# Token tiles of a hybrid layer: the convolution two slots behind its projection, the output projection in the next tile's first slots, and y gathered ahead

## The chip, the cores and the metric

The kernel runs on all 8 cores of one Trainium2 chip. Each core works on its own 2048 of the 16,384 tokens, with its own engines and DMA queues, and nothing is exchanged between cores. The metric is the device time in microseconds (us) of the slowest core, the median of repeated executions.

Engines are named as the profile names them: PE is the matmul engine (TensorE), DVE is VectorE, ACT is ScalarE, POOL is GpSimd, and SP only issues DMAs and waits. POOL issues DMAs on a queue of its own (q0, software) and SP on another (q1, hardware).

## What is computed

One layer of a decoder trunk, in float32 with bf16 matmuls inside:

```
x = LN(x)
h = x @ w_in + b_in                           # 1024 -> 2560: a_val, a_gate, b_gate, c_gate, v (512 each)
a = silu(LN(causal_dwconv31(a_val * sigmoid(a_gate))))
s = b_gate * causal_dwconv3(c_gate * v)
x = LN1(alpha * x + [a, s] @ w_out + b_out)
r = alpha * x + MoE(x)                        # 4 groups of 4 experts: top 1 group, top 2 experts in it
x = LN2(r + sigmoid(r @ w_pg + b_pg) * (p @ w_pp))
```

Each expert is silu(x w_gate) * (x w_up), 1024 -> 256, times its weight, and then w_down, 256 -> 1024.

## The kernel before

One program per core goes through three parts. Each engine has its own list of work (`pe_1`, `act_1`, `dve_1`, `pool_1`, `sp_1` for part 1, `_m` for part 2, `_l` for part 3) and runs it in order; engines wait for each other by semaphores. The order within a list is written by hand.

**Part 1, tiles and slots.** The 2048 tokens are four tiles of 512, each of four row tiles of 128. For each tile `tt` there are eight slots `sl`. In slot `sl` PE projects one slab of columns (`proj`, L350): two banks of 128 columns in slots 0 to 3 (a_val and a_gate), three in slots 4 to 7 (the short convolution's group). DVE combines them: `glu` (L622) in slots 0 to 3, `short` (L654 to L670) in slots 4 to 7. The output of `glu` is regrouped by SP with four small DMAs per slot (L1014) into G, from which PE computes the 31-tap convolution as matmuls (`conv`, L373); before the change that is done in slots 4 to 7, four slots behind its projection.

The rest of a tile's work lies in the next tiles. In tile `tt + 1`: statistics of the convolution's output (`ystat`) and its normalization (`ynorm`) in slot 0, its transposes (`ctr`, L383) and the activation (`swish`) in slot 1, the output projection (`outp`, L394, one call per row tile) in slots 2 to 4, with the residual, its statistics and the LayerNorm on DVE (`resid` L687 to L696, `norm` L701 and L703). In slots 4 to 7 the result is split into a high bf16 part `hib` (`hicast`, L546, ACT) and a remainder `lob` (`low`, L710, DVE); both are transposed by PE (`split`) and copied out by ACT (L555), and give the router's logits (`logits`). In tile `tt + 2` the choice of experts and of slots in the experts' buffers follows: `choose_a` (slot 0, L716 to L750), `choose_b` (slot 1), `choose_c` (slot 2, ends with `dst`, L802), all chains of small DVE operations that wait for each other, with two small groups of PE matmuls between them (`rank`, `rank_over`). Then POOL scatters each row tile of `hib` to its slots in memory (`scatter`: three indirect DMAs per row tile, L922, L925, L929). `hib` has four buffers, so `hicast(tt, j)` waits for the scatter of row tile `j` of the tile before.

There are thus six rounds of the tile loop, the last two with no projection. SP also loads x, stores the LayerNorm output (L1038), fills the experts' buffers in memory with zeros (L1028), and POOL copies expert weights to bf16 in memory every second slot (L1282; `COPIED`, `weights_in`). PE's outputs rotate over six banks: a job waits until the sixth job before it has been read.

**Part 2, experts.** SP loads the scattered rows (L1321), PE transposes them, and runs 16 experts (L1143, L1164). The weights of the experts in `COPIED` come from the bf16 copy by SP's queue; those of the others are converted on the way from float32, by POOL's queue (L1267, L1274).

**Part 3, the end.** For each of 16 row tiles `g` the two experts' sum is gathered from memory by an indirect DMA of POOL (L1634) into a ring `yr` of eight buffers. The engines' lists are software-pipelined by a step `t`: in step `t` POOL gathers `g = t`; DVE adds alpha times the LayerNorm output, loaded by SP (L1662), for `g = t` (L1598, below "r"), does the gate's product (L1609) for `t - 3`, the sum (L1615) for `t - 4` and the last scale (L1624) for `t - 7`; POOL adds the last bias (L1651) for `t - 7`; SP stores row tile `t - 8` (L1667). POOL's list in a step is gather, three tiny operations for `t - 5`, and the add.

## Time and profile before

| | us |
|---|---|
| median of 3 executions | 984.22 |
| lowest and highest | 980.85 and 985.22 |
| the profiled execution, its own time | 985.06 |
| its span, slowest core (core 1) | 983.4 |
| spans of the eight cores | 943.6 to 983.4 |
| busy in the span: PE, DVE, ACT, POOL | 625.9, 462.1, 304.1, 205.2 |

The span runs from the first to the last instruction of a core. All times below are microseconds from the span's start, on core 1. Busy shares are averages over parts with different limits, so they bound nothing by themselves: they are to be read part by part.

### The profile page before, as it was taken

To read this page: it belongs to the slowest core of one execution; us is meant where nothing else is said; L and a number is where in the kernel's file an instruction comes from. 1 tells how busy PE (TensorE), PEld (TensorE's weight loads), DVE (VectorE), ACT (ScalarE), POOL (GpSimd) and SP (SyncE) were. 2 spreads that over 40 slices of the span, in tenths; PEclk is the share of its full clock that TensorE was granted. 3 is DMA by queue.
4 is the path that set the end of the run, shared out by engine and by line. 5 is a ranking of instruction groups with operands and counts; after the bars stand their busy time and mean duration, and the time that the engine had idled before them with its cause. 6 is when DMAs were issued, how large, how long until landed. Compare 5 with 4: busy or idle time off the path is not lost.

```text
span 983.4 us, 13139 instructions; the slowest of 8 cores (943.6 to 983.4 us)
## 1 busy us (share of the span) xinstructions
PE 625.9 (64%) x3969; PEld 320.4 (33%) x3969; DVE 462.1 (47%) x936; ACT 304.1 (31%) x422; POOL 205.2 (21%) x285
## 2 busy tenths in 40 slices
PE   0545679994879769678230169975889396545670
PEld 0222344462335434343120135443344142112220
DVE  0556445974578346867625023321334243423463
ACT  1511135243413530342220123222121256334362
POOL 1323002201043003311331300000000203223257
PEclk9977779997998979798655579987989789677695
DMA  8793995996066966598483659499784843243222
GB/s 172 154 169 69 248 275 95 205 121 186 11 132 89 144 126 111 93 121 178 110 175 93 116 157 265 126 279 213 210 284 111 253 161 89 82 129 109 84 98 115
DMA packets 49744, 146.52 MB, mean 149 GB/s; under 512 B 14974, under 2 KB 17550, under 8 KB 48790
## 3 DMA queue, kind: packets, MB, share of 16 engines
q1 hardware_dynamic: 40774, 96.84, 34.0%
q0 software_dynamic: 8896, 48.78, 30.3%
q8 instruction: 36, 0.59, 0.3%
q14 instruction: 38, 0.31, 0.1%
HBM read 139.56 MB, written 60.53 MB: 203 GB/s over the span
## 4 chain that ended last, share of the span: by engine, by line
PE 34%; DMA 24%; DVE 16%; issue 10%; ACT 6%; POOL 5%; SPq 4%; DVEq 1%; POOLq 1%; ACTq 0%
PE pb L350 11%; DMA arena<-y_spill,dst_i 7%; PE pb L1143 6%; DMA arena<-xslot_spill 5%; PE pb L1164 5%; DMA xslot_spill<-arena,dst_i 4%; PE pb L373 3%; DMA arena<-arena 3%; POOL arena L1651 2%; PE pb L1533 2%; DMA pps<-pp 2%; DVE arena L687 2%; DMA arena<-cw_spill 2%; DVE arena L691 1%; DMA arena<-rows 1%
## 5 line engine op out<-in xcount | busy, mean ns | idle before, releaser
L350 PE MATMUL pb<-arena 128*128 128x512 bf16 x640 | 164.9, 419 | 43.7 <-DVE arena L622 20.7
L350 PEld LDWEIGHTS pb<-arena 128*128 128x128 bf16 x640 | 65.3, 105 | 131.9 <-issue 76.2
L1143 PE MATMUL pb<-arena 128*128 128x416 bf16 x512 | 94.8, 344 | 0.0
L1533 PE MATMUL pb<-arena 128*128 128x512 bf16 x256 | 73.9, 440 | 0.0
L1230 DVE TENSOR_TENSOR arena<-pb,arena 128x416 f32<-128x416 f32 x32 | 18.9, 590 | 107.9 <-DMA arena<-cw_spill 61.0
L1598 DVE SCALAR_TENSOR_TENSOR arena<-arena 128x1024 f32<-128x1024 f32 x16 | 19.6, 1225 | 99.6 <-DMA arena<-y_spill,dst_i 93.9
L1164 PE MATMUL pb<-arena 128*128 128x512 bf16 (+1 forms) x256 | 63.3, 402 | 2.1 <-DVE arena L1208 2.0
L1143 PEld LDWEIGHTS pb<-arena 128*128 128x128 bf16 x512 | 50.4, 99 | 42.5 <-issue 3.7
L394 PE MATMUL pb<-arena 128*128 128x512 bf16 x256 | 62.1, 386 | 1.7 <-DVE t L764 1.7
L1540 PE MATMUL pb<-arena 128*128 128x512 bf16 x64 | 23.9, 463 | 57.5 <-DVE arena L1609 57.5
L1651 POOL TENSOR_TENSOR arena<-arena 128x1024 f32<-128x1024 f32 x16 | 39.3, 2461 | 79.5 <-DVE arena L1624 79.2
L510 ACT ACTIVATE arena<-pb,pps 128x512 f32<-128x512 f32 x32 | 21.9, 685 | 105.9 <-PE pb L350 101.4
L373 PE MATMUL pb<-arena 128*128 128x128 bf16 x576 | 45.2, 225 | 4.3 <-DVE arena L670 3.2
L622 DVE SCALAR_TENSOR_TENSOR arena<-pb,pps,arena 128x512 bf16<-128x512 f32 x16 | 12.0, 749 | 68.8 <-ACT arena L510 53.5
L1119 PE MATMUL pb<-idb,arena 128*128 128x128 bf16 x192 | 18.7, 256 | 40.0 <-DMA arena<-xslot_spill 32.5
L546 ACT CAST arena<-arena 128x1024 bf16<-128x1024 f32 x16 | 16.9, 1053 | 88.4 <-DMA xslot_spill<-arena,dst_i 78.9
L1175 ACT COPY arena<-pb 128x1024 bf16<-128x1024 bf16 x24 | 24.3, 1012 | 56.8 <-PE pb L1119 56.8
L710 DVE TENSOR_TENSOR arena<-arena 128x1024 bf16<-128x1024 f32 x16 | 19.5, 1221 | 43.7 <-ACT arena L546 43.7
L1533 PEld LDWEIGHTS pb<-arena 128*128 128x128 bf16 x256 | 27.8, 111 | 37.5 <-issue 18.9
L555 ACT COPY arena<-pb 128x1024 bf16<-128x1024 bf16 x32 | 31.3, 1019 | 25.3 <-PE pb L402 17.6
L1634 POOL DMA_INDIRECT arena<-y_spill,dst_i x16 | 16.1, 1006 | 110.1 <-PE pb L1508 106.6
L402 PE MATMUL pb<-idb,arena 128*128 128x128 bf16 x128 | 12.2, 252 | 39.6 <-ACT arena L546 24.4
(237 smaller groups left out, 1088.6 us busy)
## 6 DMA issues: line engine op xcount, KB each, us to landing
we_spill<-w_e POOLq DMA_DIRECT2D x13, 1536.0 KB, 20.3
arena<-we_spill SPq DMA_DIRECT2D x39, 512.0 KB, 12.9
arena<-xs SPq DMA_DIRECT2D x32, 512.0 KB, 17.1
y_spill<-arena SPq DMA_DIRECT2D x24, 512.0 KB, 11.1
x_spill<-arena SPq DMA_DIRECT2D x16, 512.0 KB, 7.5
arena<-x_spill SPq DMA_DIRECT2D x16, 512.0 KB, 5.4
out<-arena SPq DMA_DIRECT2D x16, 512.0 KB, 2.8
xslot_spill<-arena SPq DMA_DIRECT2D x1, 6144.0 KB, 39.9
```

Of the source, the lines that this page charges most:

```text
L350: i_ = pe.matmul(b[:, :], slab[sl][:, dc, k * 128:(k + 1) * 128], xnT[:, dc, :], start=dc == 0, stop=dc == 7)
L373: pe.matmul(o, G[:, blk, j:j + 128], Tm[:, blk, j, :], start=j == 0, stop=False)
L394: pe.matmul(b[:, :], catT[:, c, j * 128:(j + 1) * 128], wo[:, c, hs], start=c == 0, stop=False)
L510: a.activation(sgv[:, n % 2, :], bank_of["p", tt, sl, 1][:], f, bias=ppc(col)).then_inc(s["act"], up("act", ("emptied", ("p", tt, sl, 1))))
L555: a.copy(dst, bank_of[k, tt, j][:].bitcast(BF16).rearrange("p (c t) -> p c t", c=8)).then_inc(s["act"], up("act", ("emptied", (k, tt, j))))
L687: done(v.scalar_tensor_tensor(r1, r1, mv_in[:, g, 0:1], bc_ag, ALU.subtract, ALU.mult))
L1143: i_ = pe.matmul(banks[k][:, 0:WN], wgu[:, n % 5, u, dc, fc * 128:(fc + 1) * 128], xT[:, gi % 2, dc, cols], start=dc == 0, stop=dc == 7)
L1164: i_ = pe.matmul(banks[half_of[x_, h]][0:m, :], hid[:, n2 % 6, fc, off:off + m], wdn[:, n2 % 8, fc, h * 512:(h + 1) * 512], start=k == 0, ...
L1175: a.copy(xT[:, gi % 2, :, o:o + 128], banks[7][:].bitcast(BF16).rearrange("p (c t) -> p c t", c=8)).then_inc(s["act"], up("act", ("xT", x_)))
L1533: pe.matmul(bg[:, :], rT[:, k, dc, :], wpg[:, dc, hs], start=dc == 0, stop=False)
L1540: i_ = pe.matmul(banks[6 + h][:, :], pT[:, k, kc, :], wpp[:, kc, hs], start=kc == 0, stop=kc == 1)
L1651: q.tensor_tensor(ob[:, g % 3, :], ob[:, g % 3, :], bc_b2, ALU.add).then_inc(s["pool"], up("pool", ("ob", g)))
```

## The change

The same operations are done; their order and distances change.

- Part 1: `conv` moves from slots 4 to 7 to slots 2 to 5, two slots behind its projection. `ystat` moves to slot 6 and `ynorm` and `ctr` to slot 7 of the same tile. In the next tile `swish` opens slot 0 and `outp` with `resid` has one row tile in each of slots 0 to 3; `norm` is in slots 1 to 4, `hicast` and `low` in slots 2 to 5, `split` and `logits` in slots 3 to 5, `choose_a` in slot 6, `choose_b` in slot 7. `choose_c` and all scatters follow in slot 0 of the tile after that, the four scatters of rows first and the eight of weights behind them. The loop has five rounds in place of six.
- The four loads of the residual's rows move from slot 0 to slot 6 of the tile before; `ident` and `pps` are loaded ahead of x, and DVE computes the statistics of x before it waits for them; slab 2 of w_in is issued a little later, the loads of tile 1's x are spread over slots 0 to 3, the tables' loads go to slot 4, the zero fill from slot 5 to slot 6.
- Expert 3 is no longer copied to bf16 ahead; it is loaded straight from float32 by POOL's queue after the last scatters. The copies start at slot 0 of tile 1. The loads of experts 0, 1, 2 are issued in slots 0, 4, 5 of round 4 in place of 0, 1, 5.
- Part 3: the ring `yr` has ten buffers; step 0 gathers row tiles 0, 1 and 2, and step `t` gathers `t + 2`.

The core of the diff. Added and kept lines of each engine's loop; lines that are only removed stand in the kernel above, and the list `jobs`, ACT's loop and the buffer indices (`g % 8` to `g % 10`) change in the same sense.

```diff
-COPIED = tuple(range(3, 16))
+COPIED = tuple(range(4, 16))
...
+            for tt in range(5):
+                cur, prv = tt < 4, tt >= 1
                 for sl in range(8):
...
                     if cur:
                         proj(tt, sl)
...
+                    if prv and sl < 4:
+                        outp(tt - 1, sl)
+                    if cur and 2 <= sl <= 5:
+                        conv(tt, sl - 2)
                     if prv and sl == 3:
...
+                        split(tt - 1, 0)
+                    if prv and sl == 4:
+                        split(tt - 1, 1)
+                        logits(tt - 1, 0)
+                        split(tt - 1, 2)
+                        logits(tt - 1, 1)
+                    if prv and sl == 5:
+                        split(tt - 1, 3)
+                        logits(tt - 1, 2)
+                        logits(tt - 1, 3)
+                    if cur and sl == 7:
+                        if tt < 3:
+                            xtr(tt + 1, range(8))
+                        if prv:
+                            rank(tt - 1)
+                        ctr(tt)
+                    if sl == 0 and tt >= 2:
                         rank_over(tt - 2)
+            rank(3)
+            rank_over(3)
...
+            for j in range(4):
+                xstat(0, j)
             v.wait_ge(s["ld_pps"], at("ld_pps", 0))
             v.tensor_copy(idb[:], idf[:]).then_inc(s["dve"], up("dve", "idb"))
-            for j in range(4):
-                xstat(0, j)
...
+            for tt in range(5):
+                cur, prv = tt < 4, tt >= 1
                 for sl in range(8):
...
                     if cur and sl < 4:
                         glu(tt, sl)
                         if tt == 0 and sl == 0:
                             v.wait_ge(s["ld_dw"], at("ld_dw", 0))
                         if tt == 0:
                             taps(sl)
...
+                    if prv and sl < 4:
+                        resid(tt - 1, sl)
+                    if cur and sl < 4 and tt < 3:
+                        xstat(tt + 1, sl)
+                    if tt == 0 and sl == 7:
...
+                    if prv and sl == 0 and tt >= 2:
                         choose_c(tt - 2)
...
+                    if prv and 1 <= sl <= 4:
+                        norm(tt - 1, sl - 1)
+                    if prv and 2 <= sl <= 5:
+                        low(tt - 1, sl - 2)
+                    if cur and sl == 6:
+                        ystat(tt)
+                        v.wait_ge(s["pe"], at("pe", ("cv", tt, 3)))
+                        if tt < 3:
+                            v.tensor_copy(G[:, :, 0:8], G[:, :, 128:136]).then_inc(s["dve"], up("dve", ("gh", tt + 1)))
                     if prv and sl == 6:
...
+                        choose_a(tt - 1)
                     if cur and sl >= 4:
                         short(tt, sl - 4)
+                    if prv and sl == 7:
+                        choose_b(tt - 1)
+            choose_c(3)
...
-            slab_load(2)
             q.wait_ge(s["dve"], at("dve", "c0"))
             q.wait_ge(s["dve"], at("dve", "mvh"))
             power("rsh", mv_in[0:32, 16, 1:2], rs_in[0:32, 16:17], m=32)
             shift("nbh", mv_in[0:32, 16, 0:1], rs_in[0:32, 16:17], nb_in[0:32, 16:17], m=32)
+            slab_load(2)
             for j in range(4):
...
+            for tt in range(5):
+                cur, prv = tt < 4, tt >= 1
                 for sl in range(8):
...
+                    if prv and sl < 4:
+                        g = (tt - 1) * 4 + sl
+                        q.wait_ge(s["dve"], at("dve", ("mv1", g)))
+                        power(("rs1", g), mv1[:, g, 1:2], rs1[:, g:g + 1])
                     if cur and tt < 3 and sl < 4:
                         rsx(tt + 1, sl)
...
+                    if cur and sl == 6:
+                        q.wait_ge(s["dve"], at("dve", ("mvy", tt)))
+                        power(("rsy", tt), mvy[:, :, 1], rsy[:], 4)
+                        shift(("nby", tt), mvy[:, :, 0], rsy[:], nby[:], 4)
+                    if tt >= 2 and sl == 0:
+                        for j in range(4):
+                            scatter(tt - 2, j)
+                        for j in range(4):
+                            scatter_w(tt - 2, j)
                     weights_in(q, tt, sl)
+            for j in range(4):
+                scatter(3, j)
+            for j in range(4):
+                scatter_w(3, j)
...
+            sp.dma_start(out=idf[:], in_=ident).then_inc(s["ld_pps"], up("ld_pps", None, 16))
+            sp.dma_start(out=pps[:], in_=pp).then_inc(s["ld_pps"], up("ld_pps", 0, 16))
             sp.dma_start(out=xth, in_=xs[0:HALO, :]).then_inc(s["ld_xh"], up("ld_xh", 0, 16))
             for j in range(4):
                 xs_load(0, j)
-            sp.dma_start(out=idf[:], in_=ident).then_inc(s["ld_pps"], up("ld_pps", None, 16))
-            sp.dma_start(out=pps[:], in_=pp).then_inc(s["ld_pps"], up("ld_pps", 0, 16))
...
+                    if tt == 0 and sl < 4:
+                        if sl == 0:
+                            for j in range(4):
+                                sp.wait_ge(s["act"], at("act", ("xcb", 0, j)))
+                        xs_load(1, sl)
...
+                    if prv and 1 <= sl <= 4:
+                        j = sl - 1
+                        sp.wait_ge(s["dve"], at("dve", ("x1", tt - 1, j)))
+                        g = (tt - 1) * 4 + j
+                        sp.dma_start(out=x1_dram[g * 128:(g + 1) * 128, :], in_=R[:, j, :]).then_inc(
+                            s["st_x1%d" % j], up("st_x1%d" % j, tt - 1, 16))
+                    if tt == 0 and sl == 6:
                         sp.wait_ge(s["dve"], at("dve", "zero"))
...
+                    if cur and sl == 6:
+                        for j in range(4):
+                            if tt:
+                                sp.wait_ge(s["st_x1%d" % j], at("st_x1%d" % j, tt - 1))
+                                sp.wait_ge(s["dve"], at("dve", ("lob", tt - 1, j)))
+                            else:
+                                sp.wait_ge(s["dve"], at("dve", "rows2"))
+                            sp.dma_start(out=R[:, j, :], in_=rows_of(xs, tt * 4 + j, HALO)).then_inc(
+                                s["ld_r%d" % j], up("ld_r%d" % j, tt, 16))
...
-            k = (tt * 8 + sl - 6) // 2
-            if (tt, sl) >= (0, 6) and sl % 2 == 0 and k < len(COPIED):
+            k = (tt * 8 + sl - 8) // 2
+            if tt >= 1 and sl % 2 == 0 and k < len(COPIED):
...
-            n = {(4, 0): 0, (4, 1): 1, (4, 5): 2}.get((tt, sl))
+            n = {(4, 0): 0, (4, 4): 1, (4, 5): 2}.get((tt, sl))
...
-                if g < 16:
-                    if g >= 8:
-                        q.wait_ge(s["act"], at("act", ("on", g - 8)))
-                    q.indirect_dma_start(out=yr[:, g % 8, :], out_offset=None, in_=y_dram[:, :],
+                for g in range(3) if t == 0 else (t + 2,):
+                    if g >= 16:
+                        continue
+                    if g >= 10:
+                        q.wait_ge(s["act"], at("act", ("on", g - 10)))
+                    q.indirect_dma_start(out=yr[:, g % 10, :], out_offset=None, in_=y_dram[:, :],
                                          in_offset=bass.IndirectOffsetOnAxis(ap=dst_i[:, g, 0:1], axis=0)).then_inc(
-                        s["ld_yr%d" % (g % 8)], up("ld_yr%d" % (g % 8), g, 16))
+                        s["ld_yr%d" % (g % 10)], up("ld_yr%d" % (g % 10), g, 16))
```

## Rows read from the trace of the kernel before

**Rows 1.** Busy time per stretch (columns: length, engines, PEclk, DMA share, GB/s).

```profile
152.00:233.00 81.00, 74.59 (x564) 40.26 (x562) 57.07 (x97) 36.40 (x46) 15.54 (x32) 0.98 0.84 163
233.00:342.00 109.00, 83.07 (x588) 43.89 (x588) 70.32 (x166) 37.08 (x49) 26.48 (x45) 0.87 0.56 94
342.00:434.00 92.00, 73.22 (x506) 38.40 (x506) 61.35 (x145) 24.68 (x33) 17.98 (x23) 0.89 0.71 115
434.00:574.00 140.00, 42.61 (x337) 26.21 (x335) 60.57 (x189) 27.66 (x36) 39.47 (x49) 0.59 0.66 139
574.00:770.00 196.00, 166.28 (x924) 86.14 (x921) 61.76 (x105) 50.87 (x76) 1.07 (x2) 0.92 0.75 208
804.00:939.00 135.00, 79.27 (x355) 31.16 (x353) 47.69 (x72) 58.69 (x86) 40.56 (x51) 0.79 0.33 102
```

**Rows 2.** Timeline of DVE, part 3 (start, length, line, [idle before <-releaser]).

```profile
804.56 1.22 DVE L1598 SCALAR_TENSOR_TENSOR arena<-arena 128x1024 f32<-128x1024 f32 x1
...
853.88 1.23 DVE L1598 SCALAR_TENSOR_TENSOR arena<-arena 128x1024 f32<-128x1024 f32 x1 [10.25 <-DMA arena<-y_spill,dst_i]
...
857.73 1.22 DVE L1624 TENSOR_TENSOR arena<-arena 128x1024 f32<-128x1024 f32 x1
869.06 1.22 DVE L1598 SCALAR_TENSOR_TENSOR arena<-arena 128x1024 f32<-128x1024 f32 x1 [10.11 <-DMA arena<-y_spill,dst_i]
...
938.83 1.22 DVE L1598 SCALAR_TENSOR_TENSOR arena<-arena 128x1024 f32<-128x1024 f32 x1 [7.82 <-DMA arena<-y_spill,dst_i]
```

**Rows 3.** Timeline of POOL in part 3, the gather inside the same step.

```profile
861.59 1.04 POOL L1634 DMA_INDIRECT arena<-y_spill,dst_i  x1 [0.15 <-issue]
```

**Rows 4.** Timeline of DVE, part 1: tile 3's begin, choose_a's end, last short.

```profile
342.54 0.75 DVE L622 SCALAR_TENSOR_TENSOR arena<-pb,pps,arena 128x512 bf16<-128x512 f32 x1 [7.98 <-ACT arena L510]
...
351.91 0.45 DVE L750 TENSOR_REDUCE b_<-tb 128x12 f32<-128x288 f32 x1
...
433.59 0.75 DVE L670 SCALAR_TENSOR_TENSOR arena<-pb,pps,arena 128x512 bf16<-128x512 f32 x1 [0.24 <-DVE arena L666]
```

**Rows 5.** Timeline of PE: the first expert's first matmuls.

```profile
574.13 7.90 PE L1143 MATMUL pb<-arena 128*128 128x416 bf16 x32
```

**Rows 6.** Timeline of POOL: load of experts 0, 1; last tile's scatter.

```profile
440.59 1.16 POOL L1267 DMA_DIRECT2D arena<-w_e  x2 [0.31 <-issue]
...
535.67 1.01 POOL L922 DMA_INDIRECT xslot_spill<-arena,dst_i  x1 [32.92 <-DVE ftot L887]
```

**Rows 7.** The chain that ended last, in order of time (start, length, what).

```profile
469.64 10.59 DMA xslot_spill<-arena,dst_i
```

**Rows 8.** Timeline of DVE, start: the cast that waits for pps.

```profile
23.75 0.23 DVE L812 CAST idb<-idf 128x128 bf16<-128x128 f32 x1 [18.59 <-DMA pps<-pp]
```

**Rows 9.** Timeline of SP's queue: the issue of the zero fill.

```profile
95.58 26.83 SPq L1028 DMA_DIRECT2D xslot_spill<-arena  x1
```

**Rows 10.** Timeline of PE, part 3: the same matmuls in successive row tiles.

```profile
796.80 1.89 PE L1533 MATMUL pb<-arena 128*128 128x512 bf16 x8
...
802.52 1.89 PE L1533 MATMUL pb<-arena 128*128 128x512 bf16 x8
```

**Rows 11.** Timeline of SP's queue in part 3: the load of row tile 11.

```profile
861.94 0.39 SPq L1662 DMA_DIRECT2D arena<-x_spill  x1
```

**Rows 12.** Its issue line's loads: time from issue to landing.

```profile
DMA to landing us min/median/max: 3.9/5.4/10.4
```

**Rows 13.** Timelines of POOL and DVE near the end: the two adds at once.

```profile
960.06 3.19 POOL L1651 TENSOR_TENSOR arena<-arena 128x1024 f32<-128x1024 f32 x1
...
961.34 4.13 DVE L1624 TENSOR_TENSOR arena<-arena 128x1024 f32<-128x1024 f32 x2
```

**Rows 14.** Page, part 5: POOL's last add as a group.

```profile
L1651 POOL TENSOR_TENSOR arena<-arena 128x1024 f32<-128x1024 f32 x16 | 39.3, 2461 | 79.5 <-DVE arena L1624 79.2
```

**Rows 15.** Regroup transfers (L1014), issue to landing: tiles 0 and 3, slot 0.

```profile
DMA to landing us min/median/max: 26.0/26.6/27.2
...
DMA to landing us min/median/max: 18.3/18.5/18.9
```

207 lines of the change are left out of this document (58 added, 149 removed).

## The prediction

> **What bounds the kernel now.** I read the spans of the cores first, then the busy time per stretch, then the timeline of each engine where a stretch is much longer than its busiest engine, and last the chain of waits. The stretches [rows 1] show three kinds of part. In the experts' part (574 to 770) PE is busy 166 of 196 us: the change hardly touches it. In tiles 1 to 3 (81, 109 and 92 us) PE is busy 73 to 83 and DVE 57 to 70, so both are near the bound, and tile 2, which adds the choices, has 26 us in which PE waits. In the tail (434 to 574) and in part 3 (804 to 939) no engine is busy even 60% of the time: these are chains.
>
> Part 3 is the clearest. From 804.56 to 938.83 DVE takes ten row tiles, 13.4 us each, and before most of them it is idle for 8 to 10 us for the gather of y [rows 2]. The ring of dependences is: r at 853.88, DVE's step ends at 858.95 (5.1 us), POOL's add takes 2.46 [rows 14], only then does POOL's list come to the next gather, at 861.59 [rows 3], and r of it starts at 869.06: 7.5 us after the issue [rows 2]. Sum 15.2, later 13 to 14. Nothing else in the step is as long.
>
> In part 1 two things wait: PE for the chain of choices (choose_a runs from 343.3 to 352.4, 9.1 us, and stands ahead of everything else of DVE in slots 0 and 1 [rows 4]), and ACT's `hicast` for the scatter of the tile before: 10.6 us in the chain [rows 7]. The tail runs from the last `short`, which ends at 434.3 [rows 4], to the experts' first matmul at 574.13 [rows 5]: 139.8 us. The last scatter starts at 535.67 [rows 6]; from there to 574.13 are 38.5 us, the same in both kernels.
>
> **Part 3, the gathers.** Issued two steps earlier (three in flight at the start), the gather's 7.5 us are hidden if the step P obeys 3P >= 5.1 + 2.5 + 7.5, so P >= 5.0. What is late next? PE at full clock takes 5.7 per row tile (796.80 to 802.52) [rows 10]. The load of the LayerNorm output is issued only after the store of an earlier tile, 861.94 for row tile 11, that is two steps ahead [rows 11], and lands in 5.4 [rows 12]: 861.94 + 5.4 - 853.88 = 13.5 over two steps, P >= 6.7. And DVE and POOL get in each other's way: with both adds at once POOL's took 3.19 and two of DVE's 4.13 in place of 2.4 [rows 13]. If the three DVE operations that read two SBUF tiles (1.23, 1.22 and 1.22) and POOL's 2.46 and about 1 of its tiny ones exclude each other, P >= 7.1. DMA traffic per step is the same, so its share of 0.33 at 13.5 [rows 1] becomes 0.56 at 8, and landings get longer. I take P = 8.0; the ends are 6.7 and 10. Ten steps: 134.3 - 80 = 54 saved (34 to 67). The drain after 938.83 keeps its form and costs the same.
>
> The Trainium skill (SBUF — State Buffer, "Who interferes with whom") says that a VectorE instruction with two SBUF inputs and a GpSimd instruction that reads SBUF block each other for the whole instruction. The lengthened adds [rows 13] agree with it. By this rule alone the step would be 7.1, and the part would save 63.
>
> **The start and tile 0.** DVE waited 18.6 us for ident and pps before any statistics [rows 8]. Their loads stood behind x in SP's queue, so x was nearly complete by then; now three of the four row tiles' statistics can be done while the fourth lands. That brings 5 (0 to 9), and all of POOL's slab loads follow it. Against it: the loads of tile 1's x come one per slot behind each regroup and in front of DVE's next `glu`, and tile 0's first regroup took 27 us [rows 15], so slot 1 waits for it where slot 2 did. Against it too: the residual's rows, now needed in slot 0 of tile 1, are queued behind the zero fill, which holds SP for 26.8 [rows 9]. For it: `conv` in slots 2 and 3 fills time in which PE waits. I take -10 for start and tile 0 together (-20 to +10).
>
> **Tiles 1 to 3.** DVE's work per tile is unchanged in tiles 2 and 3: 70.3 busy in tile 2, and about 80 with the gaps between chained operations (choose_a's 33 operations alone take 9.1) . PE's 83 at a clock of 0.87 [rows 1] is near 75 at full clock. So the floor is 80. The loads per slot are uneven: slot 6 holds ystat, choose_a and short (16 us of DVE, 5 of PE), slots 3 to 5 more than 11 of PE and 6 to 10 of DVE; and at the tile's end DVE waits for transposes, their copies and the first projection, some 6 us beyond what choose_b covers. Tile 2: 109 becomes 90 (80 to 109): -19. Tile 1 now holds its own choose_a and choose_b: 81 becomes 88 (80 to 96): +7. Tile 3, up to the last short, gives choose_b to the tail and has no statistics of x: 92 becomes 78 (70 to 92): -14. Twelve indirect DMAs stand in POOL's list ahead of the next rs1, 14.7 us at 1.23 a piece, about what DVE needs to come back to it. The regroups must now land within two slots, some 19 us; in tile 3 the first took 18.3 to 18.9 beside a copy [rows 15]: just enough.
>
> **The tail.** After the last short DVE has 60.6 busy [rows 1] less ystat and choose_a(2), which are now done: about 58 with its gaps, and some 11 of waits for rs1 behind the scatters and for the split's round trip: dst(3) at about 69. With the 38.5 behind it, 107. But POOL's DMA queue is in order: experts 0 and 1, issued at 440.6 [rows 6], held back the scatter of 469.64 until 480.2 [rows 7], so an expert takes 19.8. Now experts 0, 1 and 2 are issued at about 31, 42 and 42 after the last short and end at 91 or later, and the last scatter, issued at 69, lands behind them: about +14. I take 121 (107 to 135): -19. Expert 3's load, 19.8 us beside the first rows' loads, has until the fourth expert and is hidden; without that cover it costs 19.8.
>
> **Sum.** -10 + 7 - 19 - 14 - 19 - 54 = -109. The profiled execution took 985.06, so 876; the median shown is 0.8 below it, which changes nothing.
>
> **Rivals.**
> 1. *The parts overlap less than I draw* (0.18). Part 1 is bound by DVE's one list; choose_a in slot 6 still stands in front of two shorts and the next tile's transposes. Then tiles and tail give only what the tail's earlier start gives, -10, start and tile 0 nothing: 985 - 54 - 10 = 921. For it: DVE's gaps [rows 4]. Against it: 26 us of PE's waiting in tile 2.
> 2. *Part 3's step is held by the shared access of DVE and POOL and by slower landings* (0.12). The rule named above, at its worst: each POOL operation, the gather's issue too, waits for a DVE operation of 1.2 and delays the next one, some three times a step: P = 7.1 + 3.6 = 10.7, saving 27: 903.
> 3. *Larger* (0.08): tiles at the floor of 80, 80 and 70, the tail at 107, P = 6.7, the start -20: 985 - 20 - 1 - 29 - 22 - 33 - 67 = 813. All at once is unlikely; 813 to 846 is this case.
> 4. *Slower* (0.04): the regroup decides. `conv` and the `glu` two slots on wait for it. If it lands in L beside copies, a tile's two successive pairs of slots take L + 2 each in place of 19. In tile 0 L was 27 [rows 15]: 2 x 10 x 3 tiles = +60, and 936. It turns the whole change slower from L = 35, where 2 x 18 x 3 = 108 eats the 109.
> 5. *Nothing* (0.02): the gather's wait is replaced by an equal one in part 3, the x1 load say, and part 1 gives nothing. Against it: that load is two steps ahead already.
>
> **How the numbers follow.** My forecast has 0.56, with its own range 846 to 905. The likeliest time is 876. Rivals 1 and 2 end at 921 and 903 and set the upper end, 925; the lower end, 846, leaves out rival 3. Outside are 0.08 below and about 0.1 above. Within 0.5% (5 us, about what a measurement of this kernel can tell from no change): rival 5 alone, 0.02. Slower: 0.04. Faster: 0.94.
>
> **What would show it.** In part 3 the distance between two r's is near 8 and DVE's wait for the gather is gone; PE's granted clock is higher; POOL's adds average over 2.6. If the idle time before r is now put to the x1 load, the two-step loop binds. In part 1 tile 2 takes 90, tile 1 more than 81, ACT's wait for scatters shrinks, and the last scatter lands long after its issue, behind three experts. The tail is near 121. I am wrong if the regroups land later than 19 and DVE or PE names them, if the residual's rows hold tile 1, or if the experts' part is longer than 196 because its first rows and expert 3 collide.

## The result, and the profile of the changed kernel

The changed kernel takes 932.06 us (median of 4 runs, 926.12 to 944.32) against 984.72 for the kernel before on the same chip (980.85 to 989.04): ratio 0.944, 95% interval 0.937 to 0.952. The forecast was 876 with 846 to 925, so the sign was right and 53 of 109 us came. In some executions the cores of one die take some per cent longer at a lower granted clock: the ratios leave these out, while medians and ranges hold them. The profiled execution took 926.12, with a span of 924.5 where the one of before had 983.4.

Below are busy times per stretch of the changed kernel. Tiles start at their first `glu`; the last short convolution ends tile 3. The columns are those of [rows 1].

```profile
0.00:139.60 139.60, 72.14 (x561) 41.53 (x561) 67.69 (x123) 43.30 (x65) 31.22 (x53) 0.87 0.75 178
139.60:241.40 101.80, 86.65 (x584) 47.94 (x584) 68.53 (x153) 37.65 (x48) 17.75 (x32) 0.85 0.72 133
241.40:356.80 115.40, 87.02 (x590) 48.23 (x589) 70.25 (x166) 37.53 (x48) 28.83 (x44) 0.82 0.61 106
356.80:458.90 102.10, 75.35 (x529) 40.80 (x528) 60.56 (x129) 23.22 (x31) 22.11 (x28) 0.82 0.69 119
458.90:582.40 123.50, 34.88 (x281) 20.90 (x280) 50.76 (x150) 19.84 (x26) 38.82 (x48) 0.60 0.62 129
582.40:778.00 195.60, 165.62 (x923) 85.77 (x920) 62.23 (x105) 50.93 (x76) 1.07 (x2) 0.92 0.70 208
788.50:880.70 92.20, 83.39 (x443) 36.37 (x443) 63.48 (x81) 69.64 (x101) 59.23 (x50) 0.91 0.55 191
```

The differences, cut at the same events in both traces: start and tile 0 151.2 to 139.6 (-12), tile 1 82 to 102 (+20), tile 2 109 to 115 (+6), tile 3 92 to 102 (+10), tail 140 to 123 (-16), experts' matmuls to the first r 208 to 206 (-2), first to last r 157 to 92 (-65), the drain -1. Together -59, the difference of the spans. Part 3 gives more than the whole gain. Tiles 1 to 3, where the forecast put -26, lost 36. PE's granted clock went the same two ways: in tiles 1 to 3 it fell from 0.98, 0.87 and 0.89 [rows 1] to 0.85, 0.82 and 0.82, in part 3 it rose from 0.79 to 0.91.

**Part 3.** The timeline of DVE, to be set against [rows 2]: the r's are 7.1 us apart (ten steps from 809.5 to 880.67), where before they were 13.4 apart. In these steps none waits for the gather any more; some wait for the load of x1.

```profile
836.91 1.73 DVE L1594 SCALAR_TENSOR_TENSOR arena<-arena 128x1024 f32<-128x1024 f32 x1 [2.77 <-DMA arena<-x_spill]
842.55 1.22 DVE L1594 SCALAR_TENSOR_TENSOR arena<-arena 128x1024 f32<-128x1024 f32 x1
851.97 1.23 DVE L1594 SCALAR_TENSOR_TENSOR arena<-arena 128x1024 f32<-128x1024 f32 x1 [3.37 <-DMA arena<-x_spill]
864.82 3.22 DVE L1594 SCALAR_TENSOR_TENSOR arena<-arena 128x1024 f32<-128x1024 f32 x1 [0.36 <-DMA arena<-x_spill]
```

One step of POOL there. From this addition to the next are 7.0 us, and POOL is busy 6.5 of them (0.75 in two lines left out); over the ten steps it is busy 56 of 71. Its operations are as long as they happen to meet one of DVE's: the gather's issue, here 1.83, took 1.04 before [rows 3], the addition takes 2.34 or 3.37.

```profile
842.63 3.37 POOL L1648 TENSOR_TENSOR arena<-arena 128x1024 f32<-128x1024 f32 x1
846.18 1.83 POOL L1631 DMA_INDIRECT arena<-y_spill,dst_i  x1 [0.18 <-issue]
848.80 0.57 POOL L1640 TENSOR_TENSOR arena<-arena,half 128x1 f32<-128x1 f32 x1
849.67 2.34 POOL L1648 TENSOR_TENSOR arena<-arena 128x1024 f32<-128x1024 f32 x1
```

**Tiles 1 to 3.** The timeline of PE at the three waits that matter: the convolution of channel block 3 waits for the tile's last regroup. In tiles 1 to 3 of the trace of before there is no such wait.

```profile
202.34 1.12 PE L373 MATMUL pb<-arena 128*128 128x128 bf16 x9 [5.86 <-DMA arena<-arena]
317.01 1.12 PE L373 MATMUL pb<-arena 128*128 128x128 bf16 x9 [13.67 <-DMA arena<-arena]
431.27 1.12 PE L373 MATMUL pb<-arena 128*128 128x128 bf16 x9 [19.30 <-DMA arena<-arena]
```

What stood beside it in tile 3: SP's queue with a store of x1 and, 2.8 us behind it, the last regroup's four DMAs (in this kernel L1014 is the store and L993 the regroup); POOL's with the experts' copies; and the chain, in which the regroup is the longest piece.

```profile
384.82 0.33 SPq L1014 DMA_DIRECT2D x_spill<-arena  x1
387.57 2.48 SPq L993 DMA_DIRECT2D arena<-arena  x4
```

```profile
381.84 0.58 POOL L1278 DMA_DIRECT2D we_spill<-w_e  x1
385.11 0.61 POOL L1278 DMA_DIRECT2D we_spill<-w_e  x1
393.79 0.58 POOL L1278 DMA_DIRECT2D we_spill<-w_e  x1
```

```profile
389.47 41.55 DMA arena<-arena
431.27 1.12 PE pb L373 x9
```

Two copies are under way or queued when the regroup is issued, and a third follows 6 us later. (A copy lands in 21 us, the median of twelve; these three in 33, the time in the queue counted.) They come so close together because the first, in slot 0 of POOL's list, stands behind that slot's twelve scatters, the last of which is issued 23 us into the tile: the copies of slots 0, 2 and 4 then go out within 12 us. In tile 2, also with scatters, it is 19 us, and in tile 1, where there are none yet, 31; PE's waits fall in the same order, 19.3, 13.7 and 5.9. The regroup takes 41.6 us and not 18 [rows 15]; in the kernel before their median was 2.0 (L1014 there, issue to landing):

```profile
DMA to landing us min/median/max: 1.9/2.0/27.2
```

The wait passes on: `ystat`, which waits for the convolution's last eviction, is the head of DVE's slot 6, in front of choose_a and all four shorts.

```profile
437.27 2.47 DVE L681 BATCH_NORM_STATS2 sty<-arena 128x6 f32<-128x512 f32 x4 [21.65 <-ACT arena L525]
```

**Start.** DVE's wait for ident and pps [rows 8] is gone and the first `glu` comes at 43.1 where it was 47.8; then DVE waits for tile 1's x, whose load stands behind the first regroup:

```profile
43.11 0.75 DVE L626 SCALAR_TENSOR_TENSOR arena<-pb,pps,arena 128x512 bf16<-128x512 f32 x1 [8.50 <-ACT arena L510]
70.01 0.69 DVE L615 BATCH_NORM_STATS2 stx<-arena 128x6 f32<-128x512 f32 x1 [20.51 <-DMA arena<-xs]
```

### The profile page after: what moved, and what is told of

Read it like the earlier page. It is cut to its first block, busy times and chain, and to the rows that moved or that the text cites. A ratio compares the mean times of both kernels' runs of the same rounds, so it can differ in the third digit from the quotient of the medians.

```text
span 924.5 us, 13135 instructions; the slowest of 8 cores (898.7 to 924.5 us)
## 1 busy us (share of the span) xinstructions
PE 621.3 (67%) x3969; PEld 327.6 (35%) x3969; DVE 469.2 (51%) x936; ACT 303.5 (33%) x422; POOL 237.0 (26%) x287
## 3 DMA queue, kind: packets, MB, share of 16 engines
q0 software_dynamic: 9264, 48.78, 32.3%
## 4 chain that ended last, share of the span: by engine, by line
PE 31%; DMA 29%; DVE 13%; issue 10%; POOL 8%; ACT 4%; SPq 3%; DVEq 1%; POOLq 1%; ACTq 0%
DMA arena<-arena 12%; PE pb L1139 6%; DMA arena<-xs 6%; DMA arena<-xslot_spill 6%; PE pb L1160 5%; PE pb L350 4%; DMA y_spill<-arena 4%; PE pb L1529 3%; PE pb L394 2%; POOL arena L1648 2%; SPq L993 2%; PE pb L373 2%; PE pb L1115 1%; POOL cw_spill L921 1%; POOL cw_spill L925 1%
## 5 line engine op out<-in xcount | busy, mean ns | idle before, releaser
L350 PE MATMUL pb<-arena 128*128 128x512 bf16 x640 | 162.8, 415 | 13.0 <-ACT arena L498 3.4
L350 PEld LDWEIGHTS pb<-arena 128*128 128x128 bf16 x640 | 65.3, 105 | 99.2 <-issue 41.6
L373 PE MATMUL pb<-arena 128*128 128x128 bf16 x576 | 50.5, 242 | 61.3 <-DMA arena<-arena 38.8
L1226 DVE TENSOR_TENSOR arena<-pb,arena 128x416 f32<-128x416 f32 x32 | 18.9, 591 | 100.8 <-DMA arena<-cw_spill 56.1
L1139 PEld LDWEIGHTS pb<-arena 128*128 128x128 bf16 x512 | 50.3, 99 | 42.9 <-issue 4.2
L1529 PE MATMUL pb<-arena 128*128 128x512 bf16 x256 | 65.3, 401 | 0.0
L373 PEld LDWEIGHTS pb<-arena 128*128 128x128 bf16 x576 | 38.5, 108 | 68.7 <-issue 64.1
L394 PE MATMUL pb<-arena 128*128 128x512 bf16 x256 | 60.6, 380 | 2.5 <-DVE t L769 2.1
L1631 POOL DMA_INDIRECT arena<-y_spill,dst_i x16 | 21.3, 1332 | 110.5 <-DMA y_spill<-arena 107.2
L492 ACT ACTIVATE arena<-arena,nb_in,rs_in 128x1024 bf16<-128x1024 f32 x16 | 19.8, 1240 | 76.2 <-POOL nb_in L895 65.4
L886 POOL TENSOR_TENSOR rs<-mv,eps 128x1 f32<-128x1 f32 x16 | 4.8, 299 | 151.5 <-DVE mv L700 91.4
L1648 POOL TENSOR_TENSOR arena<-arena 128x1024 f32<-128x1024 f32 x16 | 42.1, 2639 | 4.1 <-DVE arena L1620 3.2
L1115 PE MATMUL pb<-idb,arena 128*128 128x128 bf16 x192 | 18.2, 251 | 33.8 <-DMA arena<-xslot_spill 23.8
L1160 PEld LDWEIGHTS pb<-arena 128*128 128x128 bf16 (+1 forms) x256 | 25.2, 102 | 43.8 <-issue 20.0
L1189 ACT ACTIVATE arena<-pb 128x416 f32<-128x416 f32 x32 | 16.6, 518 | 62.5 <-PE pb L1139 40.5
L1529 PEld LDWEIGHTS pb<-arena 128*128 128x128 bf16 x256 | 25.4, 102 | 29.7 <-issue 5.2
```

The lines of the kernel that those rows point to most:

```text
L350: i_ = pe.matmul(b[:, :], slab[sl][:, dc, k * 128:(k + 1) * 128], xnT[:, dc, :], start=dc == 0, stop=dc == 7)
L373: pe.matmul(o, G[:, blk, j:j + 128], Tm[:, blk, j, :], start=j == 0, stop=False)
L394: pe.matmul(b[:, :], catT[:, c, j * 128:(j + 1) * 128], wo[:, c, hs], start=c == 0, stop=False)
L1115: i_ = pe.transpose(b[:, dc * 128:(dc + 1) * 128], xr[:, i % 4, dc * 128:(dc + 1) * 128], idb[:])
L1139: i_ = pe.matmul(banks[k][:, 0:WN], wgu[:, n % 5, u, dc, fc * 128:(fc + 1) * 128], xT[:, gi % 2, dc, cols], start=dc == 0, stop=dc == 7)
L1160: i_ = pe.matmul(banks[half_of[x_, h]][0:m, :], hid[:, n2 % 6, fc, off:off + m], wdn[:, n2 % 8, fc, h * 512:(h + 1) * 512], start=k == 0, ...
```

## Experiments

Every ratio is to the kernel before on the same chip, with its 95% interval; times differ by 1 to 2% from chip to chip. For 7 and 12 the ratio is that of the medians, of executions of 869.0 to 895.2 and of 934.5 to 961.6 us. The table holds what the profiled execution of each shows on its slowest core (us; "regroup" is the sum of PE's waits for regroups in tiles 1 to 3, "copy" the median landing of a copy in the page's issues, "step" the last ten steps of part 3).

| kernel | ratio | tile 0 ends | tiles 1, 2, 3 | tail | regroup | copy | step |
|---|---|---|---|---|---|---|---|
| before | 1 | 151 | 82, 109, 92 | 140 | 0 | | 13.4 |
| changed | 0.944 (0.937-0.952) | 140 | 102, 115, 102 | 123 | 38.8 | 21 | 7.1 |
| 1 | 0.941 (0.936-0.946) | 152 | 88, 120, 90 | 144 | 0 | 21 | 7.0 |
| 2 | 1.007 (1.000-1.014) | 143 | 105, 117, 104 | 126 | 41.6 | 22 | 13.1 |
| 3 | 0.914 (0.908-0.919) | 143 | 92, 102, 91 | 132 | 0 | 57 | 7.2 |
| 4 | 0.932 (0.927-0.937) | 132 | 102, 119, 105 | 126 | 46.6 | 23 | 7.2 |
| 5 | 0.911 (0.906-0.916) | 130 | 94, 100, 90 | 127 | 0 | 49 | 7.1 |
| 6 | 0.959 (0.951-0.967) | 153 | 82, 120, 105 | 142 | 0 | 46 | 7.0 |
| 7 | 0.901 (of medians) | 132 | 93, 99, 91 | 125 | 0 | 48 | 6.4 |
| 8 | 0.906 (0.899-0.912) | 132 | 92, 99, 88 | 125 | 0 | 47 | 6.5 |
| 9 | 0.888 (0.882-0.894) | 132 | 93, 101, 90 | 133 | 0 | 53 | 6.4 |
| 10 | 1.017 (1.009-1.024) | 141 | 112, 137, 119 | 156 | 39.0 | 73 | 7.0 |
| 11 | 0.948 (0.940-0.955) | 146 | 92, 116, 105 | 136 | 24.8 | 21 | 7.3 |
| 12 | 0.952 (of medians) | 145 | 94, 117, 107 | 129 | 28.9 | 21 | 7.5 |
| 13 | 0.935 (0.924-0.946) | 143 | 103, 116, 90 | 132 | 20.1 | 21 | 7.0 |
| 14 | 0.967 (0.959-0.976) | 152 | 106, 120, 110 | 135 | 17.2 | 23 | 7.2 |
| 15 | 0.936 (0.928-0.943) | 144 | 92, 116, 98 | 124 | 0 | 32 | 7.0 |
| 16 | 0.917 (0.913-0.922) | 135 | 92, 116, 88 | 127 | 14.5 | 29 | 7.1 |
| 17 | 0.953 (0.950-0.957) | 136 | 92, 123, 110 | 130 | 29.0 | 33 | 7.1 |
| 18 | 0.896 (0.891-0.900) | 127 | 94, 100, 91 | 130 | 9.1 | 50 | 6.4 |

Of 8 the marks are those of core 0, of 15 those of core 1.

**1. The gathers alone**

```diff
 (the kernel before, with the ring of ten)
-                g = t
-                if g < 16:
+                for g in range(3) if t == 0 else (t + 2,):
```

> The kernel before with the gathers of y issued two steps earlier and nothing else changed. Theory A (part 3 gives the whole gain, part 1 nets nothing): the row tiles of part 3 come every 7.1 us in place of 13.4, 63 us saved, 985 becomes 922, at or below the changed kernel's 932. Rival B (part 3 was shortened partly by what part 1 leaves it, or part 1 gives a third of the gain): 945 or more.

0.941: the gathers alone are as fast as the whole change.

**2. The change without its gathers**

```diff
-                for g in range(3) if t == 0 else (t + 2,):
+                for g in (t,):
```

> The changed kernel with each gather of y back in its own step (ring still of ten); part 1 as changed. Theory A: 932 + 63 = 995, not faster than the kernel before: slower by up to 1%. Rival B (part 1 gives a gain of its own): 960 to 975. In the trace the wait of r for the gather is back, 8 to 10 us a step.

1.007, and r waits for the gather again, 13.1 us a step. The two halves confirm each other: the new order of part 1, as made, gives nothing.

**3. Copies in six column blocks**

```diff
-                q.dma_start(out=we_dram[ORD[n]], in_=w_e[ORD[n]]).then_inc(
+                q.dma_start(out=we_dram[ORD[n]].rearrange("p (c f) -> c p f", c=6),
+                            in_=w_e[ORD[n]].rearrange("p (c f) -> c p f", c=6)).then_inc(
```

> The changed kernel with each expert's copy (DRAM to DRAM) described as six column blocks, so that a packet is a sixth as long; same bytes. Theory C (the last regroup of a tile is late because its small packets take turns with the copies' long ones on the DMA engines): the three waits of PE for the last regroup, 38.8 us in all, fall below 15, and the time falls by 15 to 30, to about 910. Rival D (the regroup waits for bandwidth, or for the x1 store ahead of it, whatever the packets): no change, or slower, if more packets cost more.

The waits for regroups in tiles 1 to 3 are gone, tiles 1 to 3 together are 35 us shorter, and the kernel takes 0.914. It isn't that the copies leave the DMA engines more time: from 141 to 500 us POOL's queue has 51.8% of it, in the changed kernel 47.0%. The issues of the page, with the time to landing at the end: a copy takes 57 us where it took 21, and a store of x1 12 where it took 27.

```profile
we_spill<-w_e POOLq DMA_DIRECT2D x12, 1536.0 KB, 56.9
x_spill<-arena SPq DMA_DIRECT2D x16, 512.0 KB, 12.2
```

**4. Tile 1's x loaded ahead of the first regroup**

```diff
+            for j in range(4):
+                sp.wait_ge(s["act"], at("act", ("xcb", 0, j)))
+                xs_load(1, j)
 (and the same loads taken out of slots 0 to 3)
```

> The changed kernel with the loads of tile 1's x back ahead of the first regroup, as in the kernel before. Theory E (the 20.5 us in which DVE waits for x of tile 1 ahead of the second glu is part of what the start costs): the wait goes, the first glu of tile 1 starts 5 to 15 us earlier than 139.6, 920 to 927. Rival F (the slab loads bound tile 0 and the wait only moves to them): no change within 3 us.

DVE's wait is gone and tile 1 begins at 131.7, 8 us earlier. 0.932 against 0.944; the intervals touch, so the gain in time is likely and not shown by itself. Some of it is waited for later: at the regroups 46.6 us in place of 38.8.

**5. The edits of 3 and 4 together**

> The changed kernel with both edits of the runs before: copies in six column blocks, and tile 1's x loaded ahead of the first regroup. If the two costs are independent: 0.9135 - 0.008 = 0.905 of the kernel before, tile 0 ends at 132 in place of 140 to 143, and the tiles stay at 92, 102 and 88. If what the start gives is waited for elsewhere (the regroups of tile 0 and 1 or the copies): 0.91 or more.

0.911; tile 0 ends at 130, 13 us earlier than in 3, and the tiles stay short. The ratio is 0.003 below that of 3, well inside the intervals: what the start gains in the trace isn't shown in the time.

**6. The old order with short copy rows** (the edit of 3 on top of 1)

> The kernel before (its old order of part 1) with the gathers two steps earlier and the copies in six column blocks. Theory C (the short packets help because the regroups are now needed within two slots): the old order, which waits 5 us for regroups, gains little from them: 0.935 to 0.945, and the changed order is worth about 0.03 once its regroups are in time. Rival G (short packets help everything, and the new order is worth nothing): 0.91 to 0.92.

0.959: worse than without them (1). The longer copies hold the scatters behind them in POOL's DMA queue, and the old order's `hicast` waits for those, 64.6 us in tiles 1 to 3 where it was 44.0 in 1; it was never short of regroups. So with short rows in both the new order is worth about 4.5% (3 against 6), but part of that is that it bears slow copies: against the old order in its better form (3 against 1) it is 2.7%.

**7. The last addition of part 3 on DVE**

```diff
 (on top of 5; the addition leaves POOL's list)
+                    v.wait_ge(s["dve"], at("dve", ("og", g)))
+                    v.tensor_tensor(ob[:, g % 3, :], ob[:, g % 3, :], bc_b2, ALU.add).then_inc(
+                        s["dve"], up("dve", ("ob", g)))
```

> As the kernel with both edits (short copy packets, x loaded ahead), and in part 3 the last addition of a row tile done by DVE behind its product, not by POOL. Theory H (the step of 7.1 us in part 3 is POOL's list, 6.4 busy of 7.0, its small operations and gather issues stretched by DVE's): POOL's busy time per step falls to about 2, DVE's rises to 6.3, the step becomes 6.4 to 6.8, and the end of part 3 is 1 to 3 us shorter: 6 to 12 us in all. Rival I (PE's 6.6 of 7 or the x1 load holds the step): the step stays at 7.0 to 7.2.

Step 6.4, and 6.31 in steady state (POOL busy 2.5 us of it, DVE 6.1), as theory H has it; by rival I it would have stayed at 7.0 to 7.2. The ratio, 0.901 against 0.911 (5), doesn't show a gain in time with these executions.

**8. The load of x1 one step ahead, four buffers**

```diff
-                g = t
-                if g < 16:
-                    if g >= 3:
-                        sp.wait_ge(s["dve"], at("dve", ("r", g - 3)))
+                for g in range(2) if t == 0 else (t + 1,):
+                    if g >= 16:
+                        continue
+                    if g >= 4:
+                        sp.wait_ge(s["dve"], at("dve", ("r", g - 4)))
```

> As the kernel with both edits, and in part 3 the load of the LayerNorm output goes one step ahead in SP's list, with four buffers in place of three. Theory H: the waits of r for this load, 1.3 to 4.1 us at five places, go, but POOL's list still takes about 7: step 6.9 to 7.1, gain under 3 us. Rival J (the load behind the store of an earlier tile is what holds the step): step 6.5 or less, 6 to 8 us gained.

Step 6.5, so the load behind the store was a bound of its own, which I had expected less of. In the time, 0.906 against 0.911 (5), the gain isn't shown. With the wait gone POOL comes round every 6.82 us in steady state, and DVE is busy 38.06 of 39 us. In 9 DVE has the addition to do as well and yet goes round in 6.31: what is left here is the two engines' shared access. The timeline of POOL (core 0):

```profile
798.18 1.84 POOL L1630 DMA_INDIRECT arena<-y_spill,dst_i  x1 [0.18 <-issue]
805.00 1.82 POOL L1630 DMA_INDIRECT arena<-y_spill,dst_i  x1 [0.18 <-issue]
811.81 1.84 POOL L1630 DMA_INDIRECT arena<-y_spill,dst_i  x1 [0.17 <-issue]
```

**9. The edits of 3, 4, 7 and 8 together**

> The kernel with short copy packets and x loaded ahead, and both edits of part 3: the last addition on DVE and the load of the LayerNorm output one step ahead. Each alone gave a step of 6.4 to 6.5 us in place of 7.1. If PE's 5.7 to 6.1 per row tile, or DVE's 6.3, is next: step 6.3 (3 us less than with one edit), ratio to the kernel before 0.89 to 0.90. If both edits only took away the same wait and DVE's list now binds at 6.4: as with one.

0.888, clearly faster than both kernels. That it is the fastest of all isn't shown: 18, at 0.896, took 878.9 to 886.9 us where this took 881.5 to 886.4, and one execution of 7 took 869.0. DVE's list is the step, 6.31 in steady state, with nothing waited for. It was that in 7 already, so on top of 7 the earlier load adds nothing to the step; the timeline of DVE:

```profile
805.37 1.22 DVE L1593 SCALAR_TENSOR_TENSOR arena<-arena 128x1024 f32<-128x1024 f32 x1
811.68 1.22 DVE L1593 SCALAR_TENSOR_TENSOR arena<-arena 128x1024 f32<-128x1024 f32 x1
817.99 1.22 DVE L1593 SCALAR_TENSOR_TENSOR arena<-arena 128x1024 f32<-128x1024 f32 x1
```

**10. Copies in two column blocks** (as 3, `c=2`)

> The changed kernel with each copy described as two column blocks (packets half as long), in place of one or six. Theory C (a regroup's small packets take turns with the copies' packets, so its landing is proportional to their length): about half of the gain of six blocks: PE's waits for the last regroup at 15 to 25 us in place of 38.8, ratio 0.925 to 0.935. If it is as good as six, a threshold, not proportion; if it gives nothing, the landing isn't set by packet length.

This missed wholly, 1.017: PE's waits are 39.0 us in all, now at six places, and all three tiles are longer than in the changed kernel. POOL's queue has 33,264 packets in this run and in 3, against 9,264 in the changed kernel, but they aren't the same packets. The pages sort them by size (changed kernel, 3, 10):

```profile
DMA packets 49680, 144.95 MB, mean 157 GB/s; under 512 B 14958, under 2 KB 17534, under 8 KB 48774
DMA packets 73680, 145.01 MB, mean 159 GB/s; under 512 B 30318, under 2 KB 32894, under 8 KB 73350
DMA packets 73680, 145.03 MB, mean 144 GB/s; under 512 B 36462, under 2 KB 39038, under 8 KB 73350
```

Worked out from the differences, a copy here has 256 packets between 2 and 8 KB, 6 KB each by its 1536 KB, and 1792 tiny ones (the bytes hardly grow: some 4 bytes each); with six blocks it has 768 of 2 KB and 1280 tiny ones, in the plain form 48 of 32 KB. So the packets are a fifth of the plain form's length, and the regroups are as late as beside it: their landing doesn't follow the packets' length alone. What else is different is that a copy takes 73 us, with POOL's queue at 29% of the engines' time from 141 to 500 us. What waits behind copies in the same queue is late too: a scatter issued at 523.9 took 46.4 us, and the experts' first matmuls came at 666 in place of 582.

```profile
we_spill<-w_e POOLq DMA_DIRECT2D x12, 1536.0 KB, 72.5
```

**11. The stores of x1 behind the last regroup**

```diff
-                    if prv and 1 <= sl <= 4:
-                        j = sl - 1
-                        sp.wait_ge(s["dve"], at("dve", ("x1", tt - 1, j)))
+                    if prv and sl == 4:
+                        for j in range(4):
+                            sp.wait_ge(s["dve"], at("dve", ("x1", tt - 1, j)))
```

> The changed kernel with the four stores of x1 of a tile issued behind its last regroup, not between the regroups. Theory C: the stores (512 KB in the same queue) wait under the copies as the regroups do, and what stands ahead of the last regroup is two of them: PE's waits for the last regroup fall somewhat, to 20 to 35 from 38.8; time 0 to 12 less, so 920 to 932. Rival K (the store ahead of it is what makes the regroup late, copies or not): the waits fall below 10, and the time by 25 or more.

24.8 us of waits in place of 38.8, no shorter time. What stands ahead in the same queue is about a third of the waits (the one of tile 1 is gone, those of tiles 2 and 3 are 12.8 and 11.9).

**12. The gathers one step ahead**

```diff
-                for g in range(3) if t == 0 else (t + 2,):
+                for g in range(2) if t == 0 else (t + 1,):
```

> The changed kernel with the gathers one step ahead in place of two. The ring then is two steps long: 2P >= 5.1 + 2.5 + 7.5, P >= 7.6, and landings are longer beside more traffic: P 7.6 to 8.5, so 5 to 14 us slower than the changed kernel, 0.95 to 0.96 of the kernel before. If one step is enough (the gather lands sooner than 7.5 once it isn't waited for): P 7.1 and the same time.

Step 7.5, and the wait for the gather is back, 1.5 to 5.1 us each. The ring of dependences was sized rightly (7.6); the second step ahead is worth 0.4 us a row tile. That is 4 us in ten steps, too little to show in the time.

```profile
873.68 1.23 DVE L1594 SCALAR_TENSOR_TENSOR arena<-arena 128x1024 f32<-128x1024 f32 x1 [2.74 <-DMA arena<-y_spill,dst_i]
881.33 1.23 DVE L1594 SCALAR_TENSOR_TENSOR arena<-arena 128x1024 f32<-128x1024 f32 x1 [2.58 <-DMA arena<-y_spill,dst_i]
```

**13. Eight copies, none in tile 3**

```diff
-COPIED = tuple(range(4, 16))
+COPIED = tuple(range(8, 16))
```

> The changed kernel with experts 8 to 15 copied in part 1 and not 4 to 15: experts 4 to 7 are loaded by POOL's queue from the float weights in the experts' part. The eight copies fall in tiles 1 and 2, tile 3 has none. Theory C (the copies hold the regroups): in tiles 1 and 2 the waits of PE for the last regroup stay (some 19 of 38.8), in tile 3 the 19.3 falls below 3 and the tile from 102 to 82 to 88; the total time isn't the point, since the experts' part gets slower loads. Rival L (something else of tile 3 delays the regroup, the x1 stores or the list of SP): tile 3 stays within 5 us of 102.

The cleanest of the runs, since one trace holds both cases. Tiles 1 and 2, with four copies each, are as in the changed kernel, 103 and 116; tile 3, without, takes 90 where it took 102 (82 to 88 was expected), and the third wait isn't there:

```profile
206.58 1.12 PE L373 MATMUL pb<-arena 128*128 128x128 bf16 x9 [8.19 <-DMA arena<-arena]
323.12 1.12 PE L373 MATMUL pb<-arena 128*128 128x128 bf16 x9 [11.95 <-DMA arena<-arena]
```

**14. The convolution three slots behind**

```diff
-                if cur and 2 <= sl <= 5:
-                    jobs += [("cv", tt, sl - 2)]
+                if cur and 3 <= sl <= 6:
+                    jobs += [("cv", tt, sl - 3)]
 (and conv and yev alike)
```

> The changed kernel with the convolution three slots behind its projection (slots 3 to 6), not two; everything else as changed. Theory C (a landing longer than two slots is what costs): the last regroup has 10 us more, PE's waits for it fall from 38.8 to 10 to 25, and the tiles get 3 to 8 us shorter each, less what the later ystat costs: 915 to 928. Rival M (the landing follows the copies, it grows to where they end, and the later ystat stands in the way): no gain, 930 to 945.

Slower, 0.967. The waits for regroups more than halve, but `ystat` in slot 6 now waits for a convolution of slot 6, 22.9 us in tile 2, and holds all behind it. More distance isn't the cure.

**15. Copies behind the last regroup**

```diff
+            for sl_ in {4: (0, 2, 4), 6: (6,)}.get(sl, ()):
+                n = COPIED[(tt * 8 + sl_ - 8) // 2]
+                if sl_ == 0:
+                    q.wait_ge(s["rg1"], at("rg1", (tt, 3)))
```

> The changed kernel with the first three copies of a tile issued only when the tile's last regroup has landed, the fourth in slot 6 as before; packets as in the changed kernel. Theory C: PE's waits for the last regroup fall from 38.8 to below 5. But 84 us of copies then start at about 45 us of a tile, run 25 to 35 us into the next one, and its first regroups wait: part of the gain moves there. 905 to 925. Rival L (not the copies): the waits stay above 25.

No wait for a regroup is left and tile 1 falls to 92. Tile 2 stays at 116: the copies now run beside the residual's rows, and DVE waits 19.0 us for those. 0.936. The copies hold these loads as they held the regroups.

**16. Short rows, sixteen blocks** (as 3, `c=16`)

> The changed kernel with each copy described as sixteen column blocks (rows of 384 elements): short rows. With six blocks a copy took 57 us to land, with two 72, with the plain form 21, though two and six blocks have the same number of packets: so the number of blocks sets something else than the packet. Theory N (a copy of few blocks runs on few of the DMA engines, and the regroups are in time because the other engines stay free): sixteen blocks run on all sixteen, a copy lands in 15 to 30 us, and what the regroups do is open only in how short the turns are. Theory C (short packets): the waits of PE for the last regroup are gone as with six blocks, 0.91 to 0.92. By N alone they are back at 20 to 40 us, 0.94 to 0.95. The Trainium skill (DMA: Bandwidth & Descriptors, section Why a DMA increments its semaphore by 16 and not by 1) says that a DMA is spread over the largest number of engines, at most 16, that divides its slowest dimension: 16 here, 6 and 2 in the runs before.

**17. Long rows, eight groups**

```diff
+                q.dma_start(out=we_dram[ORD[n]].rearrange("(p a) f -> a p f", a=8),
+                            in_=w_e[ORD[n]].rearrange("(p a) f -> a p f", a=8)).then_inc(
```

> The changed kernel with each copy's rows taken in eight interleaved groups and not cut: long rows, as in the changed kernel, but a slowest dimension of eight. Theory N: a copy is on eight engines and lands in 35 to 50 us in place of 21. If free engines are enough, the waits of PE for the last regroup fall below 15; but a regroup has packets on all sixteen, so those on the eight busy engines still take turns with long rows, and by theory C the waits stay at 30 or more, 0.94 to 0.97. The two theories differ most here.

With short rows (16) a copy lands in 29 us, near the plain form, and yet the waits are down to one of 14.5 and the ratio to 0.917. With long rows in eight groups (17) a copy lands in 33, and 29.0 us of waits stay, 0.953.

How many engines a copy is on can be read where it is alone in POOL's queue, between the first and the second copy of tile 1. The queue's share of the 16 engines' time there, with two blocks (10, from 156 to 172 us), six (3, 155 to 171), eight groups (17, 150 to 160) and sixteen blocks (16, 146 to 154):

```profile
q0 software_dynamic: 1325, 0.32, 13.2%
q0 software_dynamic: 1163, 0.99, 37.2%
q0 software_dynamic: 75, 0.92, 48.4%
q0 software_dynamic: 1706, 1.31, 113.1%
```

2, 6 and 8 of 16 engines would be 12.5, 37.5 and 50%; the plain form has 108.5% from 152 to 158 us, so both that and the sixteen blocks take all engines. (Why a share can exceed 100% isn't shown; perhaps packets that reach over the ends of so short a window count whole.) The rule of the Trainium skill quoted in the expectation of 16 (DMA: Bandwidth & Descriptors, section Why a DMA increments its semaphore by 16 and not by 1) gives 2, 6, 8, 16 and 16, and the trace agrees with each.

Set side by side:

| form of a copy | engines | packets | regroup |
|---|---|---|---|
| plain (changed) | 16 | 32 KB | 38.8 |
| eight groups (17) | 8 | 12 KB | 29.0 |
| two blocks (10) | 2 | 6 KB | 39.0 |
| six blocks (3) | 6 | 2 KB | 0 |
| sixteen blocks (16) | 16 | 0.75 KB | 14.5 |

Few engines alone don't save the regroups (10), as theory N would have it, and the packets' length alone doesn't order them. With packets of 2 KB and less the waits are small, and there the copy on fewer engines is the better one; with 6 KB and more they stay, on however few engines. So most of what six blocks give goes with the short rows, the rest (102 against 116 in tile 2) with fewer engines and the slower pace. By which turns in the engines a regroup gets late no run shows.

**18. The fastest kernel (9) with eight blocks** (`c=8`)

> The best kernel so far (short rows in six blocks, x ahead, last addition on DVE, LayerNorm output one step ahead; 0.888 of the kernel before) with eight blocks in place of six. If a copy's engines grow from six to eight, it lands in 40 to 45 us in place of 51 to 57, and what waits behind it in POOL's queue (the first expert's loads, the last scatters) comes earlier: tail 2 to 8 us shorter, 0.880 to 0.888. If not: the same.

0.896 (0.891 to 0.900) against 0.888 (0.882 to 0.894) with six: a copy lands in 50 us in place of 53 and not in 40 to 45, the expected gain isn't there, and 9.1 us of regroup waits came back.

## Why the forecast was wrong

- **Part 3: right, the size a little off.** Forecast 8.0 us a step, measured 7.1; -65 in place of -54. The bound from the trace for the shared access gave 7.1, and the bound from the x1 load 6.7; 7 and 8 show that both were near their limit at once. What I added for longer landings wasn't needed: a gather lands in 6.7 us in the median. By the rule of the Trainium skill that the forecast cited (SBUF — State Buffer, "Who interferes with whom") the step was 7.1 too; the trace agrees, and 7 shows it from the other side: with POOL's addition gone the step is DVE's own 6.31.
- **Start and tile 0: right.** -12 for -10. The loads of tile 1's x behind the regroups did cost, as named: 8 us (4 against the changed kernel) to 13 (5 against 3).
- **The tail: right in size, 123 for 121, by two errors that cancel.** The last scatter was to be issued 69 us after the last short convolution and came at 78. From there to the experts' first matmuls were to be 38.5 and 14 more, because the scatter was to land behind three experts' loads. It landed in 4 us: those loads took 8.5 to 28.0 us each and had all landed. The 45 us that followed were the scatters' issues and two loads of the scattered rows, 7.2 and 17.8 us.
- **The experts' part: right.** -2 for 0; the fourth expert's load stayed hidden.
- **Tiles 1 to 3: the step that failed.** Its words were "The regroups must now land within two slots, some 19 us; in tile 3 the first took 18.3 to 18.9 beside a copy: just enough". I sized every regroup by the first of a tile, which is issued ahead of the tile's copies. The last is issued behind two and with a third at its back, and took up to 41.6 us. Rival 4 had the mechanism and the wrong place for its price: not two pairs of slots in every tile, but the last regroup, whose convolution holds `ystat` and with it choose_a and the shorts. (Its 936 lies near the measured 932 by luck: it went with 54 us for part 3, and that gave 65.) Of the 63 us between forecast (256 for the three tiles) and measurement (319), 35 go with it (319 to 284 in run 5).
- **The other 28 us** (284 against 256) are the floor that I took. I divided PE's busy time out to full clock, 75, and had DVE fill the rest to 80. In run 5 PE is busy 85.3 us of tile 2's 99.5 at a granted clock of 0.88 (its window, columns as [rows 1], is below): with the regroups in time the tiles still don't run at full clock. The sign that I named, that the granted clock would be higher, came in part 3 only: in tile 1 it went from 0.98 to 0.85, and to 0.89 in run 5, and PE was busy 87 and 84 us where it was 75 before. That is the term's wrong size; what would raise the clock wasn't tried.

```profile
224.50:324.00 99.50, 85.30 (x590) 45.25 (x588) 70.30 (x167) 37.48 (x48) 31.19 (x44) 0.88 0.68 122
```

- **The range** left out only rival 4 on that side, with 0.04, and set 925 by rivals 1 and 2; the time is 7 above.

## What to carry to other kernels

When a change shortens the slack of a transfer, don't price it by the median or the first of its landings: look for the latest-issued one, and for what other queues have in flight at that moment. Bulk DRAM to DRAM copies that their issuer's list lets out close together pile up, and a small transfer beside them took 41.6 us where 18.5 had been counted on. Here their form (short rows on six engines) was a cheaper cure than moving the consumer (14) or the copies (15). Read a count of packets together with their sizes: an equal count hid packets of 2 and of 6 KB. Check a stage's parts even when its total came out: the tail was right by two errors. And where a change has two halves, time each alone: here one gave all, and the other nothing until one line elsewhere was changed.

## What the runs showed of the hardware

- A copy of 1.5 MB in the plain form lands in 21 us, and a regroup of 128 KB, issued beside three of them, took 41.6; the median regroup of the kernel before took 2.0. In rows of 384 elements the copy lands in 29 us and PE's waits for regroups are 14.5 in all, in rows of 1024 (six blocks) it lands in 57 and no regroup is waited for, in rows of 3072 (two blocks) it lands in 73 and they are 39.0.
- A copy alone in its queue took 13.2, 37.2 and 48.4% of the 16 engines' time with two blocks, six blocks and eight groups, and all of it in the plain form and with sixteen blocks: the number of engines went with the slowest dimension of the description.
- Two blocks and six give the same number of packets, 33,264 in POOL's queue, but of other sizes: 1792 and 1280 of the 2048 packets of a copy hold only some 4 bytes.
- POOL's operations on a single column took 0.18 or 0.98 us (L1643) and 0.57 or 1.44 (L1640) as they fell beside DVE's additions of two SBUF tiles, and the gather's issue 1.04 or 1.83. It goes both ways: DVE's r took 1.22 or 3.22.
